# Attention blocks of 512 queries over one pair of accumulation banks, dense units in halves with two PSUM banks of their own, value products three steps behind

**Profiler page.** One profiled execution on the slowest core, in us unless ns is written; L12 is line 12 of the kernel. 1 busy time (PEld: TensorE's weight loads), 2 busy tenths in 40 slices (PEclk: granted clock), 3 DMA queues, 4 the chain that ended last, 5 costly groups with the idle time before them and its releaser, 6 DMA issues.

```text
span 4122.8 us, 54550 instructions; the slowest of 8 cores (4076.6 to 4122.8 us)
## 1 busy us (share of the span) xinstructions
PE 3350.8 (81%) x19874; PEld 1594.3 (39%) x19874; DVE 1731.2 (42%) x2252; ACT 1391.3 (34%) x1960; POOL 109.2 (3%) x139
## 2 busy tenths in 40 slices
PE   0767777574899999999967688757579999999999
PEld 0334444222344444444423344423234444444444
DVE  2644445343643433343226355534454433343332
ACT  0624435354222222222125254445522223322321
POOL 0000000000000000000000000010000000000000
PEclk9988878786899999999989898878689999999999
DMA  9569977813644443343345799893175443344332
GB/s 166 159 140 144 152 124 126 150 44 111 205 152 123 149 128 114 122 133 117 108 112 157 149 166 129 112 160 66 62 219 169 138 128 115 114 135 134 107 92 82
DMA packets 435203, 537.08 MB, mean 130 GB/s; under 512 B 290176, under 2 KB 327168, under 8 KB 434944
## 3 DMA queue, kind: packets, MB, share of 16 engines
q1 hardware_dynamic: 300432, 462.79, 42.7%
q0 software_dynamic: 124272, 37.24, 10.3%
q10 hardware_dynamic: 10240, 33.56, 3.2%
HBM read 491.01 MB, written 102.81 MB: 144 GB/s over the span
## 4 chain that ended last, share of the span: by engine, by line
PE 64%; DVE 10%; ACT 7%; issue 6%; DMA 6%; SPq 5%; another core or an unknown queue 0%; DVEq 0%; ACTq 0%; POOL 0%; POOLq 0%
PE psall L1003 28%; PE psall L1017 15%; PE psall L745 7%; PE psall L977 5%; PE psall L751 2%; DMA stg<-w_ada 2%; ACT lnd L1163 2%; ACT SX L1139 2%; DVE xt L1398 2%; DVE vst L1357 1%; DVE mixo L1471 1%; SPq L580 1%; PE psall L930 1%; SPq L617 1%; DVE hrow L1402 1%
## 5 line engine op out<-in xcount | busy, mean ns | idle before, releaser
L1003 PE MATMUL psall<-hT,wis 128*128 128x512 bf16 x5632 | 1245.8, 380 | 8.0 <-DVE actb L1523 5.0
L1003 PEld LDWEIGHTS psall<-hT,wis 128*128 128x128 bf16 x5632 | 549.8, 98 | 670.2 <-issue 15.7
L1017 PE MATMUL psall<-wosb,actb 128*128 128x512 bf16 x2816 | 632.3, 384 | 47.1 <-DVE actb L1523 39.0
L1139 ACT ACTIVATE SX<-psall 128x1024 bf16<-128x1024 f32 (+2 forms) x456 | 429.4, 960 | 585.8 <-PE psall L858 187.9
L1523 DVE TENSOR_TENSOR actb<-psall,sil 128x512 bf16<-128x512 f32 x352 | 243.4, 691 | 808.5 <-ACT sil L1221 808.5
L1221 ACT ACTIVATE sil<-psall 128x512 f32<-128x512 f32 x352 | 210.0, 597 | 1016.3 <-PE psall L1003 1013.7
L745 PE MATMUL psall<-hT,wqk 128*128 128x512 bf16 x1536 | 406.9, 425 | 39.4 <-ACT hT L1114 20.0
L1017 PEld LDWEIGHTS psall<-wosb,actb 128*128 128x128 bf16 x2816 | 275.1, 99 | 379.6 <-issue 71.9
L977 PE MATMUL psall<-wout_sb,mx 128*128 128x512 bf16 x1024 | 250.0, 389 | 13.3 <-DVE xt L1503 13.3
L745 PEld LDWEIGHTS psall<-hT,wqk 128*128 128x128 bf16 x1536 | 161.7, 108 | 253.3 <-issue 128.2
L751 PE MATMUL psall<-wT,hT 128*128 128x512 bf16 x1024 | 250.1, 395 | 7.9 <-issue 4.1
(11 more groups left out here) (103 smaller groups left out, 2666.4 us busy)
## 6 DMA issues: line engine op xcount, KB each, us to landing
wis<-wi_scr SPq DMA_DIRECT2D x176, 1024.0 KB, 5.0
stg<-w_ada SPq DMA_DIRECT2D x96, 512.0 KB
vu_scr<-vst SPq DMA_DIRECT2D x128, 192.0 KB
wi_scr<-w_ffn_in POOLq DMA_DIRECT2D x64, 352.0 KB
xt<-w_ffn_out SPq DMA_DIRECT2D x44, 512.0 KB, 6.9
V<-vu_scr SPq DMA_DIRECT2D x108, 192.0 KB, 7.9
xt<-x SPq DMA_DIRECT2D x32, 512.0 KB, 4.3
mx<-mix_scr SPq DMA_DIRECT2D x16, 1024.0 KB, 8.0
```

Source lines behind the costliest of these rows:

```text
L1003: mm = e.matmul(pb[(j % 2) * 2 + gi], lhsT=wis[N % 3][:, j % 2, gi, k, :], rhs=hT3[:, k, :], start=(k == 0), stop=(k == 7))
L1017: mm = e.matmul(pb[4 + g % 2], lhsT=actb[:, j, s * 128:(s + 1) * 128], rhs=wosb[:, j, nh * 512:(nh + 1) * 512], start=(j == 0), stop=(j == ...
L1139: e.activation(out=SX[N % 4][:, :, 0:WDT[s]], in_=both[:, :, 0:WDT[s]], func=AF.Exp).then_inc(s_ex, 1)
```

**Timings so far.**

| what | us |
|---|---|
| timed, median of 2 | 4304.52 (4257.82 to 4351.22) |
| the profiled execution's own time | 4124.39 |
| its span on the slowest core, core 7 | 4122.8 |
| spans of the eight cores | 4076.6 to 4122.8 |
| mean granted TensorE clock, core 7 | 0.917 |
| TensorE busy | 3350.8 (81%) |
| VectorE busy | 1731.2 (42%) |
| ScalarE busy | 1391.3 (34%) |
| Exp of a chunk of attention C, mean | 0.900 |
| last Exp of a closing, mean | 0.629 |

**Task.**

```python
for l in range(2):
    mod = silu(c) @ w_ada[l] + b_ada[l]
    sh1, sc1, g1, sh2, sc2, g2 = split(mod, 6)
    h = rmsnorm(x, norm_mix[l]) * (1 + sc1) + sh1
    z = h @ w_in[l]                       # 1024 -> 2560
    qa, ka, va, ub, qc, kc, vc = split(z)
    # A: 6 heads of 64; windows (128, dil 1), (512, 4), (2048, 16) merged by their softmax
    #    denominators: one sum of exp(score - slope*distance) over the three branches
    oa = rmsnorm(dilated_mixture_attention(qa, ka, va))
    # B: centred mean pooling, windows 2, 4, 8, 16, minus identity, then a 64x64 map per group
    ob = multiscale_pool(ub, w_pool[l], pool_scale[l])
    # C: 6 heads of 64 on a 64x64 grid, window of 8 rows x 16 columns, with a learned bias
    oc = rmsnorm(neighbourhood_attention(qc, kc, vc, rpb[l]))
    x = x + g1 * (concat([oa, ob, oc]) @ w_out[l])
    h2 = rmsnorm(x, norm_ffn[l]) * (1 + sc2) + sh2
    gate, up = split(h2 @ w_ffn_in[l])    # 1024 -> 2 x 2816
    x = x + g2 * ((silu(gate) * up) @ w_ffn_out[l])
return rmsnorm(x, norm_final)
```

**Change tried.**

- The chunks of A are ordered by blocks of 512 queries: for each block its D16, D1 and D4 chunks, then its closing. A D1 chunk holds 4 and a half key tiles of one block instead of two tiles of two blocks.
- A chunk of C holds the rows of one block only, with two key tiles of 4 grid rows, instead of one key tile over up to 12 grid rows of two blocks.
- One pair of accumulation banks (4 and 5) serves every block. The first value product of a block waits for the closing of the one before. `value_plan` sets the values 3 steps behind the scores, leaves 2 steps (`HOLD`) from a closing to the next block's first values, and lets up to 2 chunks of values stand in one step.
- Banks 0 to 3 hold scores alone, in turn. Dense units are halved to one bank and use banks 6 and 7 in turn; `slots` puts them first into the steps of the closings.
- ScalarE and VectorE take a unit one step later; VectorE takes units and background work ahead of the closing's multiplications; SX has 6 tiles instead of 4. The mask rows of C grow from 18 to 22.

```diff
 def chunk_list():
     chunks, evs, pair_first = [], {}, []
     for p in range(3):
         pair_first.append(len(chunks))
         for g in range(4):
-            ch, e0, e1 = a_chunks(p, g)
-            evs[len(chunks) + e0] = ("A", p, g, 0)
-            evs[len(chunks) + e1] = ("A", p, g, 1)
-            chunks += ch
+            for x in range(2):
+                chunks += [("D16", p, g, x, b) for b in ((0,), (0, 1), (0, 1), (1,))[g]]
+                chunks += [("D1", p, g, x, 0), ("D1", p, g, x, 1)]
+                chunks += [("D4", p, g, x, 0), ("D4", p, g, x + 2, 0)]
+                evs[len(chunks) - 1] = ("A", p, g, x)
     for q in range(3):
         pair_first.append(len(chunks))
-        for m in range(16):
-            for j in range(2):
-                chunks.append(("C", q, m, j, 0))
-            if m % 2 == 0 and m >= 2:
-                evs[len(chunks) - 1] = ("C", q, m // 2 - 1, (m // 2 - 1) % 2)
-        evs[len(chunks) - 1] = ("C", q, 7, 1)
+        for b in range(8):
+            chunks += [("C", q, b, j, w) for w in range(2) for j in range(2)]
+            evs[len(chunks) - 1] = ("C", q, b, b % 2)
     pair_first.append(len(chunks))
     return chunks, evs, pair_first
...
+LAG = 3
+HOLD = 2
+NSX = 6
 CHUNKS, EVS, PAIR_AT = chunk_list()
 NCH = len(CHUNKS)
-LAG = 2
 NEV = len(EVS)
+def value_plan():
+    at, n, s, free = {}, 0, 0, 0
+    while n < NCH:
+        k = 0
+        while n < NCH and n <= s - LAG and k < 2 and (n - 1 not in EVS or s >= free):
+            at.setdefault(s, []).append(n)
+            k += 1
+            if n in EVS:
+                free = s + HOLD
+            n += 1
+        s += 1
+    return at, s
...
+def slots(n, a, b):
+    hold = [s for s in range(a, b) if s in CLOSE_AT or s - 1 in CLOSE_AT]
+    rest = [s for s in range(a, b) if s not in hold]
+    if n <= len(hold):
+        return [hold[i] for i in spread(n, 0, len(hold))]
+    more = n - len(hold)
+    assert more <= len(rest)
+    return sorted(hold + [rest[i] for i in spread(more, 0, len(rest))])
...
+    tc = [("TC", n) for n in range(32)]
     for p6 in range(1, 6):
         a, b = PAIR_AT[p6 - 1], PAIR_AT[p6]
-        for i, s in enumerate(spread(8, a + 1, b - 4)):
-            put(s, ("QK", p6, i % 2, i // 2))
-    n = 0
-    for p6, cnt in ((0, 6), (1, 6), (2, 4)):
-        a = PAIR_AT[p6]
-        for s in spread(cnt, a + 3, a + 35):
-            put(s, ("TC", n))
-            n += 1
-    pool = [(cb, t2) for cb in range(2) for t2 in range(4)]
-    where = spread(3, PAIR_AT[4] + 6, PAIR_AT[5] - 2) + spread(5, PAIR_AT[5] + 1, PAIR_AT[6] - 5)
-    for (cb, t2), s in zip(pool, where):
-        put(s, ("PB", cb, t2))
-        put(s + 3, ("PW", cb, t2))
+        units = [("QK", p6, i % 2, i // 2) for i in range(16)]
+        if p6 < 4:
+            units = merged(units, tc[(0, 11, 22)[p6 - 1]:(11, 22, 32)[p6 - 1]])
+            for s, u in zip(slots(len(units), a + 1, b - 6), units):
+                put(s, u)
+        else:
+            for s, u in zip(slots(16, a + 1, b - 3), units):
+                put(s, u)
...
-        users = []
-        for s in range(NCH + LAG):
-            if s < NCH:
-                places[(l, s)] = (len(users) % 2, users[-2] if len(users) >= 2 else None)
-                users.append(("scores", s))
+        rot = 0
+        for s in range(NSTEP):
             for u in at.get(s, []):
-                add((l,) + u, 2 * (len(users) % 2), users[-2] if len(users) >= 2 else None)
-                users.append((l,) + u)
...
                 elif n in PAIR_AT:
                     for w in range(2):
-                        U = UT[(l, "QK", p6, w, 3)]
+                        U = UT[(l, "QK", p6, w, 7)]
                         e.wait_ge(s_ua if U["act"] else s_ud, U["cnt"])
-                where, before = PLACES[(l, n)]
-                place_free(e, l, before)
+                if n >= 2:
+                    e.wait_ge(s_ex, N - 1)
                 K, Q = KT[p6 % 2], QT[p6 % 2]
-                out = [pb[2 * where + h] for h in range(2)]
+                out = [pb[2 * (n % 2) + h] for h in range(2)]
...
+                    for m, ra, rb, off in c_parts(blk, w)[0]:
+                        for h in range(2):
+                            hs = slice(64 * h, 64 * h + 64)
+                            k0 = PAD + m * 256 + j * 128
+                            q = Q[hs, ra * 64:rb * 64].rearrange("p (r c) -> p r c", c=64)[:, :, 24 * j:24 * j + 40]
+                            mm = e.matmul(out[h][:, 40 * off:40 * (off + rb - ra)], lhsT=K[hs, k0:k0 + 128], rhs=q, start=True, stop=True, skip_group_check=True)
...
-                def open_acc(x, who):
-                    if owner[x] != who:
-                        if last_ev[x]:
-                            e.wait_ge(s_nm, last_ev[x])
-                        owner[x] = who
-                        return True
-                    return False
+                first = n == 0 or n - 1 in EVS
+                if first and ev_seen:
+                    e.wait_ge(s_nm, l * NEV + ev_seen)
...
-                    for mm_, off, ih0, nh in d1_tiles(c):
-                        i0 = 8 * mm_ - 8 + 8 * ih0
+                    for mm_, off, i0, nh in D1_TILES[b]:
                         lo = 64 if (g == 0 and mm_ == 0) else 0
                         hi = 64 if (g == 3 and mm_ == 8) else 128
-                        for x in range(2):
-                            first = open_acc(x, (p6, g))
-                            for h in range(2):
-                                o = pb[4 + 2 * h + x].rearrange("p (rh i) -> p rh i", rh=8)[:, :, i0:i0 + 8 * nh]
-                                o = o.rearrange("p rh (a i) -> p a rh i", i=8)
-                                r = P[lo:hi, h, off:off + 128 * nh].rearrange("p (a y n) -> p a y n", y=2, n=64)[:, :, x]
-                                r = r.rearrange("p a (rh i) -> p a rh i", i=8)
-                                mm = e.matmul(o, lhsT=V[lo:hi, mm_, 64 * h:64 * h + 128], rhs=r, start=first, stop=True, skip_group_check=True)
+                        for h in range(2):
+                            o = pb[4 + h].rearrange("p (rh i) -> p rh i", rh=8)[:, :, i0:i0 + 8 * nh]
+                            o = o.rearrange("p rh (a i) -> p a rh i", i=8)
+                            r = P[lo:hi, h, off:off + 64 * nh].rearrange("p (a rh i) -> p a rh i", rh=8, i=8)
+                            mm = e.matmul(o, lhsT=V[lo:hi, mm_, 64 * h:64 * h + 128], rhs=r, start=False, stop=True, skip_group_check=True)
...
-            for s in range(NCH + LAG):
+            for s in range(NSTEP):
                 if s < NCH:
                     scores(s)
-                if s >= LAG:
-                    values(s - LAG)
-                    if s - LAG in EVS:
-                        ev_seen += 1
-                        last_ev[EVS[s - LAG][3]] = l * NEV + ev_seen
+                for n in VAL_AT.get(s, []):
+                    values(n)
+                    ev_seen += n in EVS
                 for u in at.get(s, []):
                     unit(u)
             stage_end()
...
-                if u[0] == "QK" and u[1] == 0:
-                    which, tt = u[2:4]
-                    if which == 0:
+                if u[0] == "QK":
+                    p6, which, tt = u[1:]
...
                     if s == 0:
                         e.wait_ge(s_h, 32 * (l + 1))
-                    if N >= 4:
-                        e.wait_ge(s_pv, N - 3)
-                    both = psall[:, PLACES[(l, s)][0] * 1024:PLACES[(l, s)][0] * 1024 + 1024].rearrange("p (h n) -> p h n", h=2)
-                    e.activation(out=SX[N % 4][:, :, 0:WDT[s]], in_=both[:, :, 0:WDT[s]], func=AF.Exp).then_inc(s_ex, 1)
+                    if N >= NSX:
+                        e.wait_ge(s_pv, N - NSX + 1)
+                    both = psall[:, (s % 2) * 1024:(s % 2) * 1024 + 1024].rearrange("p (h n) -> p h n", h=2)
+                    e.activation(out=SX[N % NSX][:, :, 0:WDT[s]], in_=both[:, :, 0:WDT[s]], func=AF.Exp).then_inc(s_ex, 1)
+                if s in CLOSE_AT:
+                    ev = EVS[CLOSE_AT[s]]
+                    n_ev += 1
+                    no = l * NEV + n_ev
+                    L = lnd[no % 2]
+                    e.wait_ge(s_pv, l * NCH + CLOSE_AT[s] + 1)
+                    if no > 2:
+                        e.wait_ge(s_nm, no - 2)
+                    for h in range(2):
+                        dst, src = L[64 * h:64 * h + 64, :], pb[4 + h][64 - 64 * h:128 - 64 * h, :]
+                        if ev[0] == "C":
+                            dst = dst.rearrange("p (y r i) -> p y r i", r=8, y=2)
+                            src = src.rearrange("p (i r y) -> p y r i", r=8, y=2)
+                        e.activation(out=dst, in_=src, func=AF.Ln).then_inc(s_l1, 1)
+                    e.wait_ge(s_l1, 2 * no)
+                    e.activation(out=L[:, :], in_=L[:, :], func=AF.Exp, scale=-1.0).then_inc(s_ln, 1)
...
```

(143 more changed lines are left out.)

275 lines of the change are left out of this document (107 added, 168 removed).

**Forecast.** No engine is full in the mixers, so work order bounds them. Waits of 45, 35 and 20 us plus 15 clock, less 10 added work and 10 loads: 95 a mixer, 190 of 4304.5, about 4115 us, range 3940 to 4250.

**Outcome.** New time over old: 0.9742, so faster.

The changed kernel takes 0.9742 of the time before, 95% interval 0.9719 to 0.9764: runs at 4008.6 to 4029.0 us against runs at 4121 to 4135 us, which is about 106 us less. The median of all its runs is 4027.0 us, and that of all runs before 4224.9 us.

A forecast was written before the change was run, and what follows sets the result against it.

The forecast's parts named there:

- What bounds the mixer: In both mixers, about 735 and 715 us: no engine is full, so the order of work bounds; idle time costs clock.
- The closings: In C, TensorE waits 67.3 us a mixer for closings; two steps without values cover most of each: 45 us.
- Scores no longer behind the copies of units: In the mixers, scores' waits for units' copies, some 45 us, nearly end as units have their own banks: 35 us.
- One step more for the values: In the mixers, values one step later save half of the waits for SX, about 20 of 40 us.
- 10 us aside for such loads: In A, DMA share 1.01: part of what A gains comes back as waits for loads, 10 us a mixer.
- The clock: In the mixers, a denser TensorE should bring some clock, about 15 us a mixer.
- The other side: One pair leaves every closing open, 307 us less 134 already paid; DMA-bound A limits gains: 4430 us; slower by over 2%: 0.06.

**Why the prediction was right in direction, and which terms were wrong.**

The prediction said faster, 190 us less of 4304.5 (4.4%), 4115 us in a range of 3940 to 4250. Measured was a median of 4027.0 us and a ratio of 0.9742, 106 us less, so about 0.6 of the gain that was forecast. That the time itself fell inside the range is in part luck: 4304.5 was the median of two runs, while the runs that the ratio compares took 4121 to 4135 us before, and from their mean, 4126, the same sum gives about 3936 us, just below the range, with 4009 to 4029 measured.

Some words for what follows: a chunk is one step of attention A or C, for two heads; a dense unit is a projection or pooling product that runs between chunks; a closing is the three ScalarE and two VectorE instructions that divide a finished block of 512 queries and free its pair of accumulation banks; SX holds a chunk's exponentials.

**The main cause of the gain, as far as the runs separate it, is the order of the chunks by blocks of 512 queries: 1.8 of 2.6 points.** The kernel before with that order and dense units in halves took 0.9815 of the time (0.977 to 0.986), and with only the halves 0.9998. Before, a chunk of attention C added to two blocks, and the chunk behind a closing wrote into the very pair of banks that was being closed, so that two pairs did not help. With the chunks cut by blocks and two pairs kept, TensorE's wait for closings in the last head pair of C fell from 16.2 us to none and that head pair from 69 to 59 us, and the whole C from 277.5 to 258.7 us.

Two things limit this. The run with the block order also had smaller parts of the change in it (the steps of the value and pooling units, VectorE's units ahead of the closing's multiplications, some loads three or four steps later), which were not tried apart. And it kept two pairs. With the new order and one pair, as in the changed kernel, the last head pair of C took 66 us, and 69 with the dense units among the scores, so there the order alone gains little. What the order is worth over a single pair, with all else as before, was not run.

**The single pair of banks and the banks for the dense units are a trade that comes out about even.** In steps, as ratios to the kernel before on the same chip:

| kernel | ratio |
|---|---|
| halves alone | 0.9998 (0.997 to 1.003) |
| and block order, with the smaller parts | 0.9815 (0.977 to 0.986) |
| and values three steps behind, two steps without values after a closing (the hold), units placed there, six SX tiles | 0.973 (two runs, no interval) |
| and one pair of accumulation banks instead of two | 0.9813 (0.977 to 0.986) |
| and banks 6 and 7 for the dense units, taken a step later: the change | 0.9742 (0.972 to 0.976) |

Giving up the second pair costs about 0.8 points (33 us, on two runs against three), and what is done with the two free banks brings about 0.7.

Point by point:

- *What bounds the mixer.* The prediction held that no engine is full there and that order and waits set the time. This was right: all of the gain is in the mixers, 51.7 us in each, and the feed-forward stages did not change.
- *The closings: 45 us a mixer to be won by the hold. This is the term that was most wrong: the whole wait fell by 10.5 us. It failed in two ways.* The 67.3 us that it started from were read as the price of closings, but one piece of up to 30 us, 26.5 on average, was VectorE standing before the store of the scaled output weights, which SyncE issued behind other loads. The longest wait in the row, 28.8 us for a closing worth 3.2, said so. That wait was there after the change too, 27.4 us on average, and only stood at another instruction. With the scaling moved 12 chunks later in the kernel before, the longest piece fell from 30.0 to 6.3 us and the kernel took 25 us less (0.9939). And the closings proper, 38.0 us a mixer before, were not covered: 54.0 us after, 38.1 in C as before and 15.9 in A, where there had been none. With one pair each of the 48 closings of a mixer is on TensorE's path, and the two steps of the hold cover it only where dense units fill them. In the last head pair of C, which has only small pooling units, the wait rose from 16.2 to 21.5 us, of 36.4 us in the whole of that C.
- *Scores no longer behind the copies of units: 35 us a mixer.* The wait fell by just that, 38.4 to 2.6 us, but it was not a gain of that size. The units now wait for one another's copies: 53.1 us against 8.4, of which 27 are the store's. With the units put back among the scores, and taken a step earlier, the kernel lost 29 us over both mixers, where the prediction had 70.
- *One step more for the values: 20 us a mixer.* The waits for SX fell from 39.3 to 18.6 us, again as foreseen, but without worth that could be measured: with two steps instead of three the changed kernel has the same ratio, 0.9745 (0.9726 to 0.9765). The time went to a wait for the load of wT (the weights of the value projections), 14.6 us, in the A where the DMA share is 0.97; with two steps that wait is 1.2 us. The prediction had put 10 us aside for such loads.
- *The clock: 15 us a mixer.* TensorE was busy 24.3 us less a mixer, with some 370 matmul records more, where the prediction had 200. About 16 us of it are in C, where the mean granted clock rose from 0.77 to 0.81 (a mix of stretches at 2.4 and 1.2 GHz), so a gain of that size from the clock is borne out. The other 8 us are in A at an unchanged clock (0.864 and 0.867 on average), and no run explains them. The Trainium skill, page "TensorE: Matmul & The Clock Gate", part 1, says that the throttled state is the default and activity releases it; C agrees, with 18 us less idle time on core 2 and the higher clock.
- *The other side, every closing in the open and 4430 us.* It did not come: the closings cost 54 us a mixer, not 154 (48 times 3.2).

The sum came within a factor of two because terms that were right as waits were added as if each were time. The waits that the prediction named fell by 67 us a mixer (35.8, 20.7 and 10.5), all waits together by 28.9.

What is left open: the 0.8 points between block order alone and block order with lag, hold, placing and six tiles rest on two runs of the latter. The lag is not their cause as far as the test on the changed kernel tells; hold and placing were not tried apart. Why A is 14 us shorter as well with the block order (423.0 to 408.8 us on cores 4 to 7), where closings were hardly waited for, is not settled either: all waits of TensorE fall there by 5 us only, 100.1 to 95.0. Those for SX fall from 30.6 to 14.2 us, but they fell to 16.1 us with the halves alone too, which shortened nothing.

**What to carry to other kernels.**

Before a wait for a buffer is priced by the number of its events, look at its longest piece: one wait of 30 us in a row of 3 us events belongs to whatever held the releasing engine, and moving the waiter does not remove it. Before buying a second buffer, or giving one up, look at which chunk writes into it next: ordering the work so that a chunk belongs to one block made two pairs useful, and came with more of the gain than the moves of banks. Waits that a chain of engines passes on do not add up; more than half of those that were taken away here, 38 of 67 us a mixer, came back at the next late arrival.

**What the runs showed of the hardware.**

The idle time that the single store made was not small in either kernel: SyncE's issuing of eight loads of V took 17.17 us before and 13.53 us after, and VectorE stood for 30.9 and 32.6 us for one 256 KB tile. The Trainium skill, page "PSUM — Partial Sum Buffer", section "Engine vs sequencer instructions", says that VectorE's queue is strictly first in, first out; the traces agree: in the changed kernel VectorE ran nothing for 32.6 us although copies and multiplications stood behind the waiting one, and so ScalarE stopped for 32.1 and TensorE for 30.2 us.
